# Turning step 1's hidden tiles by DMA instead of TensorE, and swapping two tile hand-offs at the end of each feed-forward network

## The chip, the cores and the metric

The kernel runs on one core of one Trainium2 chip. The metric is the device time of one execution in microseconds (us); the kernel before takes 815.2 us, the median of three runs (814.8 to 817.2).

## The reference

The reference is a trunk of two transformer layers on a sequence of 256 rows with 1024 features. Each layer is a mixer (sparse attention in layer 0, dilated attention in layer 1) followed by a SwiGLU network; each is wrapped in RMS norms and added to the residual `h`. The change lies in the two networks alone:

```python
def swiglu(h, w_gu, w_down):
    gu = h @ w_gu
    g, u = gu[..., :D_FF], gu[..., D_FF:]
    return (jax.nn.silu(g) * u) @ w_down
...
    f = swiglu(rmsnorm(h, norm_ffn_pre[i]), ffn_w_gu[i], ffn_w_down[i])
    h = h + rmsnorm(f, norm_ffn_post[i])
```

`D_FF` is 2816, the hidden width.

## The kernel before

Every product of the model is made in three matmuls on high and low parts of both operands (`three`: high by high, high by low, low by high). ScalarE (ACT) rounds a number to its high part (`split`, `xt_out`, `ht_out` on ACT), and VectorE (DVE) subtracts to get the low part (functions of the same names on DVE).

A network (`ffn(layer, n0)`) runs in `FJ` = 11 steps j = 0 to 10 over 256 hidden columns each, and the 256 rows are two tiles, m = 0 and 1. For a tile (j, m) TensorE (PE) does `gu(j, m)`, 24 matmuls of 512 columns; ACT computes the silu, DVE multiplies (`hs_step`) and leaves the hidden tile in `hs`; the tile has to be transposed; ACT and DVE split the transposed tile into `st_hi` and `st_lo` (`end_hi` and `end_lo` for step 10); PE does `down(j, m)`, 12 matmuls. There is one pair of `st` buffers, so `ht_out(j, m)` also waits until `down(j - 1, m)` has read them.

The transpose is made in one of two ways:

- by PE: `ht_turn(j, m)` issues two transposes of 128 x 128 into PSUM, and `ht_out` reads PSUM. Before the change steps 0, 1 and 10 are turned so.
- by DMA: GpSimd (POOL) splits the 32-bit words of `hs` into two planes of 16 bits (`planes`), the queue of SyncE (SP) issues a transposing DMA (`turn_planes`, to `planes_t`), POOL merges the planes into `ht`, and `ht_out` reads `ht`. `XBAR` lists what is turned so: steps 2 to 9 before the change.

All engines work in an order that is written out by hand, and each waits on counters. PE's order at a network's start is gu(0,0), gu(1,0), turn (0,0), gu(0,1), down(0,0), turn (1,0), first half of gu(1,1), turn (0,1), second half, down(0,1), and then, for each j from 2 to 9, gu(j,0), down(j-1,0), gu(j,1), down(j-1,1). Its end is gu(10,0), half of down(9,0), turn (10,0), the other half, down(10,0), gu(10,1), down(9,1) with turn (10,1) in it, down(10,1).

Weights come in pieces of 1 MB into a ring of 7 slots. SP issues the load of piece n (two DMAs of 512 KB) once piece n - 7 has been used, and a turn that is due before a piece stands in the same queue ahead of it (`turns_before`). Network 0 begins at piece 16: gu(0) is pieces 16 and 17, gu(1) 18 and 19, down(0) 20, gu(2) 21 and 22, down(1) 23, gu(3) 24 and 25, down(2) 26 and so on. POOL also issues one load of 512 KB per network, the norm gains of the network's end (`post_gain`, into `g_ffn` in network 0, `g_post` in network 1), once `h` is ready.

Of the kernel before, what the change touches and what calls it, by code (L numbers as in the profile page):

```python
# [42 lines left out]
MT = S // P  # L43
# [67 lines left out]
    return tiles  # L111


XBAR = range(2, FJ - 1)


def xbar_no(layer, j, m):

    return MT * (len(XBAR) * layer + j - XBAR[0]) + m


TILES = dil_tiles()
# [71 lines left out]
def build(nc, x, positions, norm_mix_pre, norm_mix_post, norm_ffn_pre, norm_ffn_post, ffn_w_gu,  # L194
# [3 lines left out]
    with ctx:  # L198
# [145 lines left out]

        def turn_no(layer, j, m):

            return 6 * layer + (2 * m + j if j < 2 else 4 + m)

        def ffn_order(layer, j, m):

# [6 lines left out]

        def ht_from(j, m):

            if j in XBAR:  # L360
                return ht[:, j % 2, m, :].rearrange("p (a t) -> p a t", a=2)
            return bank(6 + m, 0, 256).rearrange("p (a t) -> p a t", a=2)

# [106 lines left out]
        def _(sp):  # L470
# [6 lines left out]
            def turns_before(n):  # L477

                for layer, first in enumerate((N_FFN0, N_FFN1)):
                    for j in XBAR:  # L480
                        if n == first + 3 * j + 6:
                            turn_planes(layer, j, 0)
                        if n == first + 3 * j + 8:
                            turn_planes(layer, j, 1)

            def load(pc, *parts):

# [105 lines left out]
        def _(pool):  # L593
# [75 lines left out]
            def halves_of(t):  # L669

                return t.bitcast(U16).rearrange("p (i k) -> p k i", k=2)

            def turn_hidden(layer):

                for j in XBAR:
                    for m in range(MT):
                        at = (j % 2 * MT + m) * 512
                        pool.wait_ge(hs_ready, ffn_order(layer, j, m) + 1)
                        pool.tensor_copy(view(planes, at, [[256, 2], [1, 256]]), halves_of(hs[:, m, :]))\  # L679
                            .then_inc(planes_ready, 1)  # L680
                        pool.wait_ge(planes_turned[m], 8 * (xbar_no(layer, j, 0) + 2))
                        if j - 2 >= XBAR[0]:
                            pool.wait_ge(ht_ready, ffn_order(layer, j - 2, m) + 1)
                        pool.tensor_copy(halves_of(ht[:, j % 2, m, :]), view(planes_t, at, [[256, 2], [1, 256]]))\  # L684
                            .then_inc(ht_merged, 1)

            for b in range(1, 4):
                pool.wait_ge(h_ready[b][1], MT)
                if b != 2:
                    post_gain(b + 1, *nexts[b])  # L690
                else:

                    pool.wait_ge(h_ready[2][0], MT)
                    pool.dma_start(h_rows.rearrange("(m p) c -> p m c", m=MT), h[:, :, :]).then_inc(h_saved, 16)
                    pool.wait_ge(h_saved, 16)
                    pool.wait_ge(xt_psum[2], 2 * MT)
                    pool.wait_ge(sq_h[2], MT)
                    pool.dma_start(h[:, :, :], h_rows.rearrange("(p m) c -> p m c", m=MT)).then_inc(h_permuted, 16)

                    pool.wait_ge(proj_done[1], LAST_E)  # L700
                    post_gain(b + 1, *nexts[b])
                if b != 2:
                    turn_hidden(b // 2)
# [3 lines left out]
        def _(act):  # L707
# [273 lines left out]
            def ffn(layer, n0):  # L981
                b = 1 + 2 * layer

                def silu_step(j, m):
                    act.wait_ge(gu_done, ffn_order(layer, j, m) + 1)
                    act.activation(silu[:, m, :], bank(gu_bank(j, m), 0, 256), ACT.Silu, scale=rs[:, m:m + 1])\  # L986
                       .then_inc(silu_done, 1)

                def ht_out(j, m):
                    if j in XBAR:  # L990
                        act.wait_ge(ht_merged, xbar_no(layer, j, m) + 1)
                        if m == 0:
                            act.wait_ge(down_first, (FJ - 1) * layer + j)
                        else:
                            act.wait_ge(piece_used, n0 + 3 * j + 2)
                    else:
                        act.wait_ge(ht_psum, turn_no(layer, j, m) + 1)
                    act.activation(view(st_of(j)[0], m * P, [[S, 2], [1, P]]), ht_from(j, m), ACT.Copy)\
                       .then_inc(ht_hi, 1)

                def step(j, nx):

                    split(nx)
                    split(nx + 1, (0,))
                    silu_step(j, 0)
                    split(nx + 1, (1,))
                    split(nx + 2, (0,))
                    ht_out(j - 1, 1)
                    split(nx + 2, (1,))
                    silu_step(j, 1)  # L1010
                    ht_out(j, 0)

                gain = 2 + layer
                split(Piece(n0 + 4))
                act.wait_ge(rs_ready[b], 1)
                silu_step(0, 0)
                xt_out(b, 1, 0, gain)
                xt_out(b, 1, 1, gain)
                ht_out(0, 0)
                silu_step(1, 0)  # L1020
                h_squares(b, 1)
                split(Piece(n0 + 5))
                act.wait_ge(rs_ready[b], 2)
                silu_step(0, 1)
                ht_out(1, 0)
                split(Piece(n0 + 6))
                ht_out(0, 1)
                silu_step(1, 1)
                split(Piece(n0 + 7))
                for it in range((FJ - 3) // 2):  # L1030
                    for s in range(2):
                        step(it * 2 + (2 + s), Piece(n0 + 8 + 6 * it + 3 * s))
                j, nx = FJ - 1, Piece(n0 + 3 * FJ - 1)
                split(nx)
                ht_out(j - 1, 1)
                split(nx + 1, (0,))
                silu_step(j, 0)
                split(nx + 1, (1,))
                ht_out(j, 0)
                split(nx + 2, (0,))  # L1040
                post_squares(b + 1, 0)
                split(nx + 2, (1,))
                silu_step(j, 1)
                ht_out(j, 1)
                if layer == 0:
                    xt_out(2, 0, 0, 1)
                    xt_out(2, 0, 1, 1)
                    h_squares(2, 0)
                post_squares(b + 1, 1)
                split(n0 + FFN_PIECES + 2)  # L1050
# [162 lines left out]
        def _(dve):  # L1213
# [349 lines left out]

            def ffn(layer, n0):
                def hs_step(j, m):
                    if j - 1 in XBAR:
                        dve.wait_ge(planes_ready, xbar_no(layer, j - 1, m) + 1)
                    dve.wait_ge(silu_done, ffn_order(layer, j, m) + 1)
                    dve.scalar_tensor_tensor(hs[:, m, :], bank(gu_bank(j, m), 256, 256), rs[:, m:m + 1],  # L1569
                                             silu[:, m, :], ALU.mult, ALU.mult).then_inc(hs_ready, 1)  # L1570

                def ht_out(j, m):
                    dve.wait_ge(ht_hi, ffn_order(layer, j, m) + 1)
                    hi = view(st_of(j)[0], m * P, [[S, 2], [1, P]])
                    dve.tensor_tensor(view(st_of(j)[1], m * P, [[S, 2], [1, P]]), ht_from(j, m),
                                      hi.bitcast(F32), ALU.subtract).then_inc(ht_ready, 1)
# [19 lines left out]
                h_rs(b, 1)  # L1596
                split(Piece(n0 + 5))
                hs_step(0, 1)
                ht_out(1, 0)
                split(Piece(n0 + 6))  # L1600
                ht_out(0, 1)
                hs_step(1, 1)
                split(Piece(n0 + 7))
# [2 lines left out]
                        step(it * 2 + (2 + s), Piece(n0 + 8 + 6 * it + 3 * s))  # L1606
                j, nx = FJ - 1, Piece(n0 + 3 * FJ - 1)
                split(nx)
                ht_out(j - 1, 1)
                split(nx + 1, (0,))  # L1610
                hs_step(j, 0)
                split(nx + 1, (1,))
                ht_out(j, 0)
                split(nx + 2, (0,))
                gain_post(2 + 2 * layer, 0)
                add_post(2 + 2 * layer, 0)
                split(nx + 2, (1,))
# [161 lines left out]
        def _(pe):  # L1779
# [476 lines left out]
            def ffn(layer, n0):  # L2256
# [10 lines left out]

                def down(j, m, pc, first=False, last=False, mid=None):
                    s_hi, s_lo = st_of(j)
                    pe.wait_ge(ht_ready, ffn_order(layer, j, m) + 1)  # L2270
                    if m == 0:
                        pe.wait_ge(lo_ready, pc.halves(2))
                    for i in range(4):
# [15 lines left out]
                def step(j, pc):  # L2289

                    pe.wait_ge(hs_ready, ffn_order(layer, j - 1, 0) + 1)
                    gu(j, 0, pc)
                    down(j - 1, 0, pc + 2)
                    pe.wait_ge(hs_ready, ffn_order(layer, j - 1, 1) + 1)
                    gu(j, 1, pc, mid=(lambda: ht_turn(1, 1)) if j == 2 else None)
                    down(j - 1, 1, pc + 2)

                def need(m):
# [11 lines left out]
                ht_turn(0, 0)  # L2310
                gu(0, 1, Piece(n0), need=need(1))
                down(0, 0, Piece(n0 + 4), first=True)
                ht_turn(1, 0)
                gu(1, 1, Piece(n0 + 2), mid=lambda: ht_turn(0, 1))
                down(0, 1, Piece(n0 + 4), first=True)
                assert owed[0] == 0
# [228 lines left out]
```

## Time and profile before

| | before |
|---|---|
| time, median of 3 runs | 815.2 us (814.8 to 817.2) |
| time of the profiled execution | 814.93 us |
| its span, first to last instruction | 812.9 us |
| granted TensorE clock, mean | 0.998 of full speed |
| PE busy | 801.4 us (99%) |
| DVE, ACT, POOL busy | 511.5, 455.5, 96.7 us |

The profiled execution's time is its span and 2.0 us around it. Times of rows are us from the start of the span. Network 0 runs from 158 to about 346, network 1 from 622 to the end.

### The profile page before, as it was taken

The page shows a single profiled execution, that of the slowest core. Times are in us where ns is not written, and L with a number is a line of the kernel's source. Part 1 is how long each engine was busy: PE and PEld are TensorE (multiplying, and loading weights), DVE is VectorE, ACT ScalarE, POOL GpSimd, SP SyncE. Part 2 cuts the span into 40 slices and gives each one's busy share as a digit, 9 for nine tenths or more (in the row PEclk, how much of TensorE's full clock was granted, in tenths as well). Part 3 has the DMA queues.
Part 4 walks back from the last instruction along what each step waited for, and adds up shares of the span by engine and source line. Part 5 has one row for each costly group of instructions (what it writes and reads, how often), then busy time and mean ns, then how long its engine had stood idle before and what let it go on. Part 6 is the DMA issues. An engine that isn't in the chain of part 4 may idle for free.

```text
span 812.9 us, 11748 instructions
## 1 busy us (share of the span) xinstructions
PE 801.4 (99%) x4377; PEld 643.5 (79%) x4377; DVE 511.5 (63%) x1073; ACT 455.5 (56%) x879; POOL 96.7 (12%) x159
## 2 busy tenths in 40 slices
PE   9999999999999999999999999999999999999996
PEld 7877675788888888788877878878877888888885
DVE  5966979786646464686565665666568765555444
ACT  7836878764535353575555666555558553535331
POOL 1000005700222222000000000000000012222210
PEclk9999999999999999999999999999999999999999
DMA  9955211166986687558444535363434667767711
GB/s 318 346 186 197 88 54 53 63 223 195 234 216 191 191 244 216 170 194 273 153 160 145 167 115 197 104 206 105 156 110 142 196 226 203 207 184 238 224 32 52
DMA packets 126312, 141.69 MB, mean 174 GB/s; under 512 B 23680, under 2 KB 109744, under 8 KB 126128
## 3 DMA queue, kind: packets, MB, share of 16 engines
q1 hardware_dynamic: 125168, 136.73, 54.6%
q0 software_dynamic: 992, 4.19, 1.3%
q8 instruction: 35, 0.57, 0.3%
q14 instruction: 21, 0.17, 0.1%
q10 hardware_dynamic: 96, 0.02, 0.0%
HBM read 134.64 MB, written 2.10 MB: 168 GB/s over the span
## 4 chain that ended last, share of the span: by engine, by line
PE 83%; DMA 6%; issue 4%; POOL 3%; DVE 2%; ACT 1%; POOLq 0%; ACTq 0%; DVEq 0%
PE ps L1785 73%; PE ps L1794 6%; DMA planes_t<-planes 6%; POOL ht L684 2%; PE ps L2062 2%; PE ps L2035 2%; POOL planes L679 1%; PE ps L1847 1%; PE ps L2073 1%; ACT junk L740 0%; ACT xd_hi L728 0%; DVE w_lo L1231 0%; DVE h L1555 0%; DVE h L1561 0%; DVE tmp L1559 0%
## 5 line engine op out<-in xcount | busy, mean ns | idle before, releaser
L1231 DVE TENSOR_TENSOR w_lo<-w_raw,w_hi 128x1024 fp32r<-128x1024 f32 x240 | 288.5, 1229 | 73.3 <-ACT w_hi L719 71.0
L719 ACT ACTIVATE w_hi<-w_raw 128x1024 fp32r<-128x1024 f32 x240 | 246.1, 1061 | 2.9 <-DMA w_raw<-in_ffn_w_gu 2.7
L1785 PE MATMUL ps<-w_hi,xt_hi 128*128 128x512 f32 x472 | 188.8, 401 | 0.0
L1785 PE MATMUL ps<-w_hi,xt_lo 128*128 128x512 f32 x472 | 183.6, 390 | 0.0
L1785 PE MATMUL ps<-w_lo,xt_hi 128*128 128x512 f32 x472 | 183.0, 390 | 0.0
L1785 PE MATMUL ps<-w_hi,xd_hi 128*128 128x512 f32 x288 | 117.4, 408 | 0.2 <-DVE w_lo L1231 0.2
L1785 PE MATMUL ps<-w_hi,xd_lo 128*128 128x512 f32 x288 | 113.2, 393 | 0.0
L1785 PE MATMUL ps<-w_lo,xd_hi 128*128 128x512 f32 x288 | 112.8, 392 | 0.0
L1785 PEld LDWEIGHTS ps<-w_hi,xt_hi 128*128 128x128 f32 x472 | 88.5, 188 | 24.5 <-issue 8.2
L986 ACT ACTIVATE silu<-ps,rs 128x256 f32<-128x256 f32 x44 | 20.9, 474 | 151.2 <-PE ps L1785 151.1
L1785 PEld LDWEIGHTS ps<-w_hi,xt_lo 128*128 128x128 f32 x472 | 88.6, 188 | 18.8
L1785 PEld LDWEIGHTS ps<-w_lo,xt_hi 128*128 128x128 f32 x472 | 88.7, 188 | 16.6 <-DVE w_lo L1231 0.3
L1569 DVE SCALAR_TENSOR_TENSOR hs<-ps,rs,silu 128x256 f32<-128x256 f32 x44 | 21.2, 483 | 107.3 <-ACT silu L986 107.3
L1785 PEld LDWEIGHTS ps<-w_hi,xd_lo 128*128 128x128 f32 x288 | 54.7, 190 | 11.8
L1785 PEld LDWEIGHTS ps<-w_hi,xd_hi 128*128 128x128 f32 x288 | 54.8, 190 | 10.9 <-DVE w_lo L1231 0.4
L1785 PEld LDWEIGHTS ps<-w_lo,xd_hi 128*128 128x128 f32 x288 | 54.9, 191 | 9.8
L1785 PE MATMUL ps<-w_hi,st_hi 128*128 128x512 f32 x160 | 62.6, 391 | 0.0
L1785 PE MATMUL ps<-w_hi,st_lo 128*128 128x512 f32 x160 | 62.3, 389 | 0.0
L1785 PE MATMUL ps<-w_lo,st_hi 128*128 128x512 f32 x160 | 62.3, 389 | 0.0
L684 POOL COPY ht<-planes_t 128x512 uint16<-128x512 uint16 x32 | 37.3, 1167 | 121.1 <-DMA planes_t<-planes 121.1
L679 POOL COPY planes<-hs 128x512 uint16<-128x512 uint16 x32 | 22.8, 713 | 129.5 <-DVE hs L1569 129.5
L1785 PEld LDWEIGHTS ps<-w_hi,st_lo 128*128 128x128 f32 x160 | 30.0, 188 | 6.3
(259 smaller groups left out, 936.0 us busy)
## 6 DMA issues: line engine op xcount, KB each, us to landing
w_raw<-in_ffn_w_gu SPq DMA_DIRECT2D x88, 512.0 KB, 5.1
w_raw<-in_dil_w_in SPq DMA_DIRECT2D x72, 512.0 KB, 4.6
w_raw<-in_ffn_w_down SPq DMA_DIRECT2D x44, 512.0 KB, 4.9
w_raw<-in_nsa_w_in SPq DMA_DIRECT2D x20, 512.0 KB, 7.3
w_raw<-in_nsa_w_o SPq DMA_DIRECT2D x8, 512.0 KB, 4.7
w_raw<-in_dil_w_o SPq DMA_DIRECT2D x8, 512.0 KB, 4.4
w_k<-in_nsa_cmp_wk SPq DMA_DIRECT2D x2, 1024.0 KB, 9.1
w_raw<-in_nsa_cmp_wv SPq DMA_DIRECT2D x2, 1024.0 KB, 11.6
```

The source lines that it names most:

```text
L679: pool.tensor_copy(view(planes, at, [[256, 2], [1, 256]]), halves_of(hs[:, m, :]))\
L684: pool.tensor_copy(halves_of(ht[:, j % 2, m, :]), view(planes_t, at, [[256, 2], [1, 256]]))\
L719: act.activation(w_hi[:, n.slot, c:c + 1024], w_raw[:, n.slot, c:c + 1024], ACT.Copy)\
L986: act.activation(silu[:, m, :], bank(gu_bank(j, m), 0, 256), ACT.Silu, scale=rs[:, m:m + 1])\
L1231: dve.tensor_tensor(w_lo[:, n.slot, c:c + 1024], w_raw[:, n.slot, c:c + 1024], w_hi[:, n.slot, c:c + 1024].bitcast(F32), ALU.subtract)\
L1569: dve.scalar_tensor_tensor(hs[:, m, :], bank(gu_bank(j, m), 256, 256), rs[:, m:m + 1], silu[:, m, :], ALU.mult, ALU.mult).then_inc(hs_read ...
L1785: ins = pe.matmul(o, s, m, start=start, stop=stop, **kw)
L1794: ins = pe.transpose(ps[0:n, b, P * k:P * k + P], src, ident[:, 0:P])
L1847: pe.transpose(bank(3, 0, P), ident[:, 0:P], ident[:, 0:P])
L2035: pe.matmul(bank(score_bank(odd), 0, 2 * n), q_t[rows, hd // 2, m * P:(m + 1) * P], k_both[rows, :, hd // G, 0:n], start=True, stop=True). ...
L2062: pe.matmul(view(ps, OT_BANK * 512 + P * j, [[1, P]], p0=DH * odd, n=DH), v_nsa[:, i // (m + 1), i % (m + 1), hk * DH:(hk + 1) * DH], p_t2 ...
L2073: ins = pe.matmul(bank(OT_BANK, P * j, P), vc_bd[:, r, P * j:P * j + P], pc_t[:, 2 * r + m, :], start=False, stop=True, skip_group_check=True)
```

## The change

`XBAR` becomes a list of tiles and takes in (1, 0) and (1, 1), in both networks. With it go:

- PE's `ht_turn(1, 0)` and `ht_turn(1, 1)`; in place of the first PE only waits for `hs` of the tile. 
- POOL gets two splits and two merges more per network. The split of (1, 0) stands ahead of `post_gain`, the merge behind it.
- SP gets two turns more per network: (1, 0) ahead of piece n0 + 9 (25 in network 0), (1, 1) ahead of n0 + 11 (27).
- On ACT and DVE `ht_out(1, 0)` moves behind the split of piece n0 + 6, right ahead of `ht_out(0, 1)`.
- At the end, `ht_out(9, 1)` moves from ahead of the silu and product of (10, 0) to behind `ht_out(10, 0)` and one more half piece. The new `ht_order` numbers the two accordingly.

```diff
@@ -111,12 +111,18 @@
     return tiles
 
 
-XBAR = range(2, FJ - 1)
+XBAR = [(1, 0), (1, 1)] + [(j, m) for j in range(2, FJ - 1) for m in range(MT)]
 
 
 def xbar_no(layer, j, m):
 
-    return MT * (len(XBAR) * layer + j - XBAR[0]) + m
+    return len(XBAR) * layer + XBAR.index((j, m))
+
+
+def xbar_of(layer, j, m):
+
+    tiles = [x for x in XBAR if x[1] == m]
+    return len(tiles) * layer + tiles.index((j, m)) + 1
 
 
 TILES = dil_tiles()
...
@@ -344,7 +350,11 @@
 
         def turn_no(layer, j, m):
 
-            return 6 * layer + (2 * m + j if j < 2 else 4 + m)
+            return 4 * layer + (m if j == 0 else 2 + m)
+
+        def ht_order(layer, j, m):
+
+            return ffn_order(layer, *{(FJ - 2, 1): (FJ - 1, 0), (FJ - 1, 0): (FJ - 2, 1)}.get((j, m), (j, m)))
 
         def ffn_order(layer, j, m):
 
...
@@ -477,11 +487,9 @@
             def turns_before(n):
 
                 for layer, first in enumerate((N_FFN0, N_FFN1)):
-                    for j in XBAR:
-                        if n == first + 3 * j + 6:
-                            turn_planes(layer, j, 0)
-                        if n == first + 3 * j + 8:
-                            turn_planes(layer, j, 1)
+                    for j, m in XBAR:
+                        if n == first + 3 * j + 6 + 2 * m:
+                            turn_planes(layer, j, m)
 
             def load(pc, *parts):
 
...
@@ -670,21 +678,30 @@
 
                 return t.bitcast(U16).rearrange("p (i k) -> p k i", k=2)
 
+            def split_hidden(layer, j, m):
+
+                pool.wait_ge(hs_ready, ffn_order(layer, j, m) + 1)
+                pool.tensor_copy(view(planes, (j % 2 * MT + m) * 512, [[256, 2], [1, 256]]), halves_of(hs[:, m, :]))\
+                    .then_inc(planes_ready, 1)
+
+            def merge_hidden(layer, j, m):
+
+                pool.wait_ge(planes_turned[m], 16 * xbar_of(layer, j, m))
+                if (j - 2, m) in XBAR:
+                    pool.wait_ge(ht_ready, ht_order(layer, j - 2, m) + 1)
+                pool.tensor_copy(halves_of(ht[:, j % 2, m, :]),
+                                 view(planes_t, (j % 2 * MT + m) * 512, [[256, 2], [1, 256]])).then_inc(ht_merged, 1)
+
             def turn_hidden(layer):
 
-                for j in XBAR:
-                    for m in range(MT):
-                        at = (j % 2 * MT + m) * 512
-                        pool.wait_ge(hs_ready, ffn_order(layer, j, m) + 1)
-                        pool.tensor_copy(view(planes, at, [[256, 2], [1, 256]]), halves_of(hs[:, m, :]))\
-                            .then_inc(planes_ready, 1)
-                        pool.wait_ge(planes_turned[m], 8 * (xbar_no(layer, j, 0) + 2))
-                        if j - 2 >= XBAR[0]:
-                            pool.wait_ge(ht_ready, ffn_order(layer, j - 2, m) + 1)
-                        pool.tensor_copy(halves_of(ht[:, j % 2, m, :]), view(planes_t, at, [[256, 2], [1, 256]]))\
-                            .then_inc(ht_merged, 1)
+                merge_hidden(layer, *XBAR[0])
+                for j, m in XBAR[1:]:
+                    split_hidden(layer, j, m)
+                    merge_hidden(layer, j, m)
 
             for b in range(1, 4):
+                if b != 2:
+                    split_hidden(b // 2, *XBAR[0])
                 pool.wait_ge(h_ready[b][1], MT)
                 if b != 2:
                     post_gain(b + 1, *nexts[b])
...
@@ -987,12 +1004,10 @@
                        .then_inc(silu_done, 1)
 
                 def ht_out(j, m):
-                    if j in XBAR:
+                    if (j, m) in XBAR:
                         act.wait_ge(ht_merged, xbar_no(layer, j, m) + 1)
-                        if m == 0:
-                            act.wait_ge(down_first, (FJ - 1) * layer + j)
-                        else:
-                            act.wait_ge(piece_used, n0 + 3 * j + 2)
+                        if j:
+                            act.wait_ge(*((piece_used, n0 + 3 * j + 2) if m else (down_first, (FJ - 1) * layer + j)))
                     else:
                         act.wait_ge(ht_psum, turn_no(layer, j, m) + 1)
                     act.activation(view(st_of(j)[0], m * P, [[S, 2], [1, P]]), ht_from(j, m), ACT.Copy)\
...
@@ -1022,8 +1037,8 @@
                 split(Piece(n0 + 5))
                 act.wait_ge(rs_ready[b], 2)
                 silu_step(0, 1)
+                split(Piece(n0 + 6))
                 ht_out(1, 0)
-                split(Piece(n0 + 6))
                 ht_out(0, 1)
                 silu_step(1, 1)
                 split(Piece(n0 + 7))
...
@@ -1032,12 +1047,12 @@
                         step(it * 2 + (2 + s), Piece(n0 + 8 + 6 * it + 3 * s))
                 j, nx = FJ - 1, Piece(n0 + 3 * FJ - 1)
                 split(nx)
-                ht_out(j - 1, 1)
                 split(nx + 1, (0,))
                 silu_step(j, 0)
                 split(nx + 1, (1,))
                 ht_out(j, 0)
                 split(nx + 2, (0,))
+                ht_out(j - 1, 1)
                 post_squares(b + 1, 0)
                 split(nx + 2, (1,))
                 silu_step(j, 1)
...
@@ -1563,14 +1578,14 @@
 
             def ffn(layer, n0):
                 def hs_step(j, m):
-                    if j - 1 in XBAR:
+                    if (j - 1, m) in XBAR:
                         dve.wait_ge(planes_ready, xbar_no(layer, j - 1, m) + 1)
                     dve.wait_ge(silu_done, ffn_order(layer, j, m) + 1)
                     dve.scalar_tensor_tensor(hs[:, m, :], bank(gu_bank(j, m), 256, 256), rs[:, m:m + 1],
                                              silu[:, m, :], ALU.mult, ALU.mult).then_inc(hs_ready, 1)
 
                 def ht_out(j, m):
-                    dve.wait_ge(ht_hi, ffn_order(layer, j, m) + 1)
+                    dve.wait_ge(ht_hi, ht_order(layer, j, m) + 1)
                     hi = view(st_of(j)[0], m * P, [[S, 2], [1, P]])
                     dve.tensor_tensor(view(st_of(j)[1], m * P, [[S, 2], [1, P]]), ht_from(j, m),
                                       hi.bitcast(F32), ALU.subtract).then_inc(ht_ready, 1)
...
@@ -1596,8 +1611,8 @@
                 h_rs(b, 1)
                 split(Piece(n0 + 5))
                 hs_step(0, 1)
+                split(Piece(n0 + 6))
                 ht_out(1, 0)
-                split(Piece(n0 + 6))
                 ht_out(0, 1)
                 hs_step(1, 1)
                 split(Piece(n0 + 7))
...
@@ -1606,12 +1621,12 @@
                         step(it * 2 + (2 + s), Piece(n0 + 8 + 6 * it + 3 * s))
                 j, nx = FJ - 1, Piece(n0 + 3 * FJ - 1)
                 split(nx)
-                ht_out(j - 1, 1)
                 split(nx + 1, (0,))
                 hs_step(j, 0)
                 split(nx + 1, (1,))
                 ht_out(j, 0)
                 split(nx + 2, (0,))
+                ht_out(j - 1, 1)
                 gain_post(2 + 2 * layer, 0)
                 add_post(2 + 2 * layer, 0)
                 split(nx + 2, (1,))
...
@@ -2267,7 +2282,7 @@
 
                 def down(j, m, pc, first=False, last=False, mid=None):
                     s_hi, s_lo = st_of(j)
-                    pe.wait_ge(ht_ready, ffn_order(layer, j, m) + 1)
+                    pe.wait_ge(ht_ready, ht_order(layer, j, m) + 1)
                     if m == 0:
                         pe.wait_ge(lo_ready, pc.halves(2))
                     for i in range(4):
...
@@ -2310,7 +2325,7 @@
                 ht_turn(0, 0)
                 gu(0, 1, Piece(n0), need=need(1))
                 down(0, 0, Piece(n0 + 4), first=True)
-                ht_turn(1, 0)
+                pe.wait_ge(hs_ready, ffn_order(layer, 1, 0) + 1)
                 gu(1, 1, Piece(n0 + 2), mid=lambda: ht_turn(0, 1))
                 down(0, 1, Piece(n0 + 4), first=True)
                 assert owed[0] == 0
```

ACT before at the start of network 0, from the silu of (0, 1) to that of (1, 1); `w_hi` rows are half pieces of weights, and the three tiles are (0, 1)'s silu, (1, 0)'s and (0, 1)'s high parts, (1, 1)'s silu:

```order
L986 ACTIVATE silu<-ps,rs 128x256
L998 ACTIVATE st_hi<-ps 128x2x128
L719 ACTIVATE w_hi<-w_raw 128x1024 x2
L998 ACTIVATE st_hi<-ps 128x2x128
L986 ACTIVATE silu<-ps,rs 128x256
```

ACT in the changed kernel:

```order
L1003 ACTIVATE silu<-ps,rs 128x256
L736 ACTIVATE w_hi<-w_raw 128x1024 x2
L1013 ACTIVATE st_hi<-ht 128x2x128
L1013 ACTIVATE st_hi<-ps 128x2x128
L1003 ACTIVATE silu<-ps,rs 128x256
```

Tile (1, 0) is read from `ht` instead of PSUM, and it now stands behind all four half pieces, directly ahead of (0, 1). DVE's low parts moved in the same way.

POOL before at the start of network 0 (`mask_dil` is the last of the masks for layer 1, `planes` a split, `ht` a merge):

```order
L665 COPY mask_dil<-mask_dil 128x128
L634 DMA g_ffn<-in_norm_ffn_post 128x1024
L679 COPY planes<-hs 128x512
L684 COPY ht<-planes_t 128x2x256
L679 COPY planes<-hs 128x512
```

POOL in the changed kernel:

```order
L673 COPY mask_dil<-mask_dil 128x128
L684 COPY planes<-hs 128x512
L642 DMA g_ffn<-in_norm_ffn_post 128x1024
L692 COPY ht<-planes_t 128x2x256
L684 COPY planes<-hs 128x512
L692 COPY ht<-planes_t 128x2x256
L684 COPY planes<-hs 128x512
```

The split of (1, 0) now stands ahead of the gains' load, and its merge behind it; the split and merge of (1, 1) follow.

ACT before at the end of network 0, from the silu of (9, 1):

```order
L986 ACTIVATE silu<-ps,rs 128x256
L998 ACTIVATE st_hi<-ht 128x2x128
L719 ACTIVATE w_hi<-w_raw 128x1024 x2
L998 ACTIVATE st_hi<-ht 128x2x128
L719 ACTIVATE w_hi<-w_raw 128x1024
L986 ACTIVATE silu<-ps,rs 128x256
L719 ACTIVATE w_hi<-w_raw 128x1024
L998 ACTIVATE end_hi<-ps 128x2x128
L719 ACTIVATE w_hi<-w_raw 128x1024
```

ACT in the changed kernel:

```order
L1003 ACTIVATE silu<-ps,rs 128x256
L1013 ACTIVATE st_hi<-ht 128x2x128
L736 ACTIVATE w_hi<-w_raw 128x1024 x3
L1003 ACTIVATE silu<-ps,rs 128x256
L736 ACTIVATE w_hi<-w_raw 128x1024
L1013 ACTIVATE end_hi<-ps 128x2x128
L736 ACTIVATE w_hi<-w_raw 128x1024
L1013 ACTIVATE st_hi<-ht 128x2x128
L757 ACTIVATE junk,ssq<-ps 128x512 x2
```

The high part of (9, 1) was the row behind the first two half pieces, ahead of the silu of (10, 0); it is now behind that of (10, 0), which is `end_hi`, and one more half piece. On DVE the low parts and the product moved alike.

## Rows read from the trace of the kernel before

**Rows 1.** The page: span, PE, the DMA queues of SP (q1) and POOL (q0).

```profile
span 812.9 us, 11748 instructions
...
PE 801.4 (99%) x4377; PEld 643.5 (79%) x4377; DVE 511.5 (63%) x1073; ACT 455.5 (56%) x879; POOL 96.7 (12%) x159
...
q0 software_dynamic: 992, 4.19, 1.3%
```

**Rows 2.** Waits of PE: engine line <- waited for: us, times, longest.

```profile
PE ps L1794 <- DVE hs L1569: 1.5, 1, 1.5
```

**Rows 3.** Timeline, PE, network 0 start: start, us, instruction.

```profile
177.06 0.39 PE L1785 MATMUL ps<-w_hi,st_hi 128*128 128x512 f32 x1
...
179.78 0.38 PE L1794 MATMUL ps<-ident,hs 128*128 128x128 f32 x2
...
182.75 0.38 PE L1794 MATMUL ps<-ident,hs 128*128 128x128 f32 x2
...
185.72 0.39 PE L1785 MATMUL ps<-w_hi,st_hi 128*128 128x512 f32 x1
```

**Rows 4.** Timeline, SP queue, networks 0 and 1.

```profile
177.47 6.39 SPq L493 DMA_DIRECT2D w_raw<-in_ffn_w_gu  x4
...
219.03 0.82 SPq L493 DMA_DIRECT2D w_raw<-in_ffn_w_down  x2
...
641.40 0.93 SPq L493 DMA_DIRECT2D w_raw<-in_ffn_w_gu  x2
```

**Rows 5.** Instructions of `planes_t`: issue of a turn to its landing.

```profile
DMA to landing us min/median/max: 2.4/2.7/6.3
```

**Rows 6.** Stretches: busy us by engine, clock, DMA share, GB/s.

```profile
176.00:182.00 6.00, 6.00 (x29) 4.95 (x28) 4.36 (x11) 2.28 (x4) 0.00 (x0) 1.00 0.94 322
182.00:184.00 2.00, 2.00 (x12) 1.62 (x11) 2.00 (x3) 0.86 (x2) 0.00 (x0) 1.00 0.12 37
```

**Rows 7.** Timeline, POOL: gains load, a merge, the slowest split.

```profile
168.35 0.55 POOL L634 DMA_DIRECT2D g_ffn<-in_norm_ffn_post  x1 [6.90 <-DVE h L1561]
...
225.74 0.76 POOL L684 COPY ht<-planes_t 128x512 uint16<-128x512 uint16 x1 [5.06 <-DMA planes_t<-planes]
...
676.09 1.68 POOL L679 COPY planes<-hs 128x512 uint16<-128x512 uint16 x1 [2.11 <-DVE hs L1569]
```

**Rows 8.** Timeline, DVE, network 0 start: hs (1, 0) and what follows.

```profile
172.57 0.48 DVE L1569 SCALAR_TENSOR_TENSOR hs<-ps,rs,silu 128x256 f32<-128x256 f32 x1
172.97 2.35 DVE L1231 TENSOR_TENSOR w_lo<-w_raw,w_hi 128x1024 fp32r<-128x1024 f32 x2
```

**Rows 9.** Timeline, network 0 end, PE.

```profile
324.47 0.39 PE L1785 MATMUL ps<-w_hi,xt_lo 128*128 128x512 f32 x1
...
327.67 0.44 PE L1794 MATMUL ps<-ident,hs 128*128 128x128 f32 x2 [1.46 <-DVE hs L1569]
...
329.34 0.40 PE L1785 MATMUL ps<-w_hi,end_hi 128*128 128x512 f32 x1
```

**Rows 10.** Timeline, network 0 end, ACT.

```profile
324.60 0.42 ACT L998 ACTIVATE st_hi<-ht 128x256 fp32r<-128x256 f32 x1 [5.18 <-POOL ht L684]
...
325.87 0.45 ACT L986 ACTIVATE silu<-ps,rs 128x256 f32<-128x256 f32 x1
326.23 1.04 ACT L719 ACTIVATE w_hi<-w_raw 128x1024 fp32r<-128x1024 f32 x1
```

**Rows 11.** Timeline, network 0 end, DVE.

```profile
325.05 0.42 DVE L1575 TENSOR_TENSOR st_lo<-ht,st_hi 128x256 fp32r<-128x256 f32 x1 [4.19 <-ACT st_hi L998]
...
327.53 1.21 DVE L1231 TENSOR_TENSOR w_lo<-w_raw,w_hi 128x1024 fp32r<-128x1024 f32 x1
328.67 0.42 DVE L1575 TENSOR_TENSOR end_lo<-ps,end_hi 128x256 fp32r<-128x256 f32 x1
```

**Rows 12.** Timeline, network 1 end, ACT.

```profile
788.85 0.47 ACT L986 ACTIVATE silu<-ps,rs 128x256 f32<-128x256 f32 x1 [2.57 <-PE ps L1785]
```

**Rows 13.** Timeline, network 1 end, PE.

```profile
790.01 0.39 PE L1794 MATMUL ps<-ident,hs 128*128 128x128 f32 x2
```

More of the change, by code:

```diff
@@ L989, in ht_out @@
                 def ht_out(j, m):
-                    if j in XBAR:
+                    if (j, m) in XBAR:
                         act.wait_ge(ht_merged, xbar_no(layer, j, m) + 1)
-                        if m == 0:
-                            act.wait_ge(down_first, (FJ - 1) * layer + j)
-                        else:
-                            act.wait_ge(piece_used, n0 + 3 * j + 2)
+                        if j:
+                            act.wait_ge(*((piece_used, n0 + 3 * j + 2) if m else (down_first, (FJ - 1) * layer + j)))
                     else:
@@ L2294, in step @@
                     pe.wait_ge(hs_ready, ffn_order(layer, j - 1, 1) + 1)
-                    gu(j, 1, pc, mid=(lambda: ht_turn(1, 1)) if j == 2 else None)
+                    gu(j, 1, pc)
                     down(j - 1, 1, pc + 2)
```

## The prediction

> **What bounds the kernel now.** I read the page first: of a span of 812.9 us PE is busy 801.4, 99% [rows 1]. Whatever the change does, it counts only as PE time removed or as a wait of PE removed or added. Then PE's waits: in either network there is one that is worth anything, 1.5 us for `hs` [rows 2]. Then the timeline at the two places that the change touches: where does PE stand still, and how much room has each hand-off that is re-routed?
>
> The one wait is at the end of network 0. PE wants to turn (10, 0) and starts at 327.67 after an idle 1.46 [rows 9]. The cause is one queue further on: ACT waited 5.18 us for POOL's merge of (9, 1), did that tile at 324.60, then a half piece, and only at 325.87 the silu of (10, 0) [rows 10]. The last matmul of gu(10, 0) starts at 324.47 [rows 9]; had ACT been free, the silu could have started about 0.4 later, 324.9. In network 1 the merge is in time: the silu starts at 788.85 and PE turns at 790.01 without a wait [rows 12, 13].
>
> **The change, part by part. (a) Transposes that PE no longer makes.** From 177.06 to 179.78 PE starts 12 matmuls, 2.72 us, or 0.227 each. From one turn to the next, 179.78 to 182.75, it starts a pair of transposes and 12 matmuls, 2.97 us; the next such stretch, to 185.72, is 2.97 too [rows 3]. A pair costs 0.25. Two pairs in each of two networks: 1.0 us less.
>
> **(b) The swap at the end.** Behind a silu PE's turn can follow in 790.01 - 788.85 = 1.16 [rows 12, 13]. With the silu at 324.9 that is 326.06, and PE's own place for the turn, behind gu's last matmul and six of down(9, 0), is 324.47 + 7 x 0.227 = 326.06 too [rows 9]. So all of 327.67 - 326.06 = 1.61 us goes. A little comes back: the half piece behind the silu starts on ACT 0.36 later, 325.26, and DVE took it 1.30 after ACT before, with `hs` in its way [rows 10, 11]; a half piece takes ACT 1.04, so DVE can have it at about 326.3, and holds it for 1.14 (327.53 to 328.67) [rows 11], until 327.5. Only then comes `end_lo`, 0.42, ready at 327.95 with 0.05 for the hand-over. PE wants it 1.67 after the turn (327.67 to 329.34) [rows 9], at 327.73. About 0.2 is lost again: gain 1.4 us, between 1.2 and 1.6. The displaced tile (9, 1) costs ACT and DVE the same 0.42 each somewhat later; it is needed only after down(10, 0) and gu(10, 1), 36 matmuls or 8 us, and both engines wait there. Network 1 gains nothing, as nothing waited.
>
> **(c) What replaces the transposes.** For (1, 1) there is room: `hs` is there about one us after gu(1, 1), and down(1, 1) comes after down(0, 1), gu(2, 0), down(1, 0) and gu(2, 1), 72 matmuls or 16 us; a turn has landed within 6.3 us of its issue at worst [rows 5]. ACT and DVE take the tile at the same place as before. Cost nothing. SP stands at most about half a us longer ahead of piece 27, which is needed steps later.
>
> For (1, 0) the tile itself also has time: down(1, 0) is 36 matmuls behind. But `ht_out(1, 0)` stands ahead of `ht_out(0, 1)` on ACT and on DVE, and (0, 1) is needed at down(0, 1), which starts at 185.72 before and, one pair earlier, at 185.47 now [rows 3]. So ACT waiting for the merge of (1, 0) makes PE wait. When is that merge?
>
> - `hs` of (1, 0) is ready at 172.57 + 0.48 = 173.05 [rows 8]. POOL's split then runs beside two of DVE's `w_lo`, 2.35 us [rows 8]; the one split that ran so took 1.68 [rows 7]. Planes are ready by 174.8 at the latest.
> - SP does not come to the turn before it has issued piece 24, which waits for the end of gu(0, 1): 177.47 [rows 4]. Its two DMAs take it 0.8 to 0.9, so the turn is issued at 178.3. This, not POOL, sets the time.
> - The turn's packets lie behind piece 24 in the same queue. The stretch from 176 to 182 has a DMA share of 0.94, the next two us 0.12 [rows 6]: piece 24 ends near 182.2. The nearest case in the trace is the turn of (3, 0): the load ahead of it was issued at 219.03 and POOL's merge began at 225.74, 6.7 later [rows 4, 7]. By that the merge of (1, 0) begins at 177.47 + 6.7 = 184.2. Bounds: not before 182.8, half a us after the queue runs empty, and not after 178.3 + 6.3 = 184.6 by the slowest landing [rows 5], but for the next point.
> - The split now delays the gains' load. POOL issued it at 168.35 [rows 7], and now about 6.5 us later, into the busy stretch. Eight loads of this queue take 1.3% of 812.9 us, 1.3 us each [rows 1]. In 176 to 182 the queue has 0.4 free, so up to 0.9 us more lie ahead of the turn, or nothing, if it is through before piece 24. Nothing follows the turn at once, as something did behind that of (3, 0), which helps; I let the two cancel and keep 184.2.
>
> A merge without DVE beside it takes 0.76 [rows 7], to 184.96. Then ACT starts, DVE starts 0.45 after it and takes 0.42 [rows 10, 11], and the second tile comes 0.37 behind the first; with 0.05 for each hand-over PE can start down(0, 1) 1.35 after the merge, at 186.3. It wants to at 185.47: **a new wait of 0.85 us.** Its point of decision is a merge that begins at 183.35. In network 1 the same load is issued at 641.40 [rows 4], 463.93 later, and the network runs alike, so the same wait: 1.7 us in all, between 0 and 4.3 (merge at 185.5, that is 184.6 + 0.9).
>
> In the Trainium skill, "DMA: Bandwidth & Descriptors", section "Queues, rings and completion order", each DMA engine takes a ring's descriptors in order and goes round between the queues by packets. The first half is what the lateness of (3, 0)'s turn shows. By the second half the gains' load, which has a queue of its own, takes its share ahead of the turn, which speaks against this change; the sum would go up by as much as 1.8 us, both networks together.
>
> **Sum**, against the profiled execution of 814.93 us (span 812.9 and 2.0 around it; the median of three runs is 815.2): - 1.0 - 1.4 + 1.7 = - 0.7, so **814.2 us**.
>
> **The rivals.**
>
> 1. *The turn is in time.* If the merge begins by 183.35 nothing waits, and the time is 814.93 - 2.4 = 812.5. For it: the DMA queue is nearly empty from 182 on [rows 6], and a turn alone lands 2.4 after its issue [rows 5]. Against it: the case of (3, 0).
> 2. *Slower: the gains' load and piece 24 both lie ahead, and the turn lands as late as any.* The merge begins at 184.6 + 1.3 = 185.9 or beyond, PE waits 2.6 us per network and more, and the time is 814.93 - 2.4 + 5.2 = 817.7. It turns slower than before at all from a wait of 1.2, a merge beginning at 184.55; it is over 0.3% slower from 2.6. For it: the 6.3 did happen [rows 5]. Against it: it was one of 32, and both networks would need it.
> 3. *The swap does little*, because DVE's half piece and `end_lo` keep PE waiting where `hs` did. Gain of (b) 0.4 in place of 1.4: 815.2. For it: by my sum DVE is late there by 0.2 already, and a half piece is 1.14. Against it: PE's place and the new time of the silu fit to 0.1.
>
> **How the numbers follow.** A measurement of this kernel can tell about 0.3%, 2.4 us, from no change. Forecast (waits of 0.4 to 2 us per network, swap as computed) 0.55, 814.2; rival 1 0.22, 812.5; rival 2 0.10, 817.7; rival 3 0.13, 815.2. Range: from rival 1 with all of the swap's 1.6, 812.3, to the upper bound of the new wait, 814.93 - 2.4 + 4.3 = 816.8; that leaves out rival 2 and part of the rest. Rival 1 ends right at 0.3% below the median, so faster gets most of it: 0.19. Slower gets rival 2: 0.09. Same 0.72.
>
> **What would show it.** (a) Four pairs fewer of PE transposes from `hs`, 8 in place of 12. (b) No idle ahead of PE's turn of (10, 0) in network 0; perhaps 0.2 ahead of the first `end_hi` matmul. (c) An idle of PE ahead of down(0, 1), 0.4 to 2 us, with ACT waiting for POOL's `ht` right before, in both networks; the first merge beginning 6 to 8 us after piece 24's issue; the gains' load near 175. What would make it wrong: a merge that is through by 184.1, or one that begins after 185.9; or a wait in the middle steps that I have not seen, as a half piece of weights that comes late behind the added turns.

## The result, and the profile after

The changed kernel takes 817.77 us, the median of 20 runs, where the kernel before takes 814.63 on the same chips: slower by a ratio of 1.003, 95% interval 1.0024 to 1.0037. The 20 times are not spread evenly. Nine lie between 815.5 and 816.7 (mean 816.1), eleven between 817.6 and 818.5 (mean 818.2), so the median stands in the upper group and its distance from before, 3.1 us, is more than that ratio says, which is the ratio of the means. The profiled execution is one of the lower group, 816.38 us.

The page of the changed kernel, span and PE:

```profile
span 814.4 us, 11756 instructions
...
PE 800.6 (98%) x4369; PEld 641.9 (79%) x4369; DVE 511.8 (63%) x1073; ACT 454.9 (56%) x879; POOL 103.9 (13%) x167
```

PE is busy 0.8 us less than before [rows 1] and the span is 1.5 longer, so there are new waits. The waits of PE:

```profile
PE ps L1800 <- DVE st_lo L1590: 3.5, 2, 2.3
...
PE ps L1800 <- ACT w_hi L736: 0.3, 1, 0.3
```

The 1.5 us for `hs` [rows 2] are gone, and two waits for `st_lo` have come, 3.5 us together, the longer 2.3. (The 0.3 for `w_hi` lie at 9 us, long before the networks, and have nothing to do with the change.) PE's timeline shows where: at the start of network 0, at its end, and at the start of network 1 (start, us, instruction, idle and what ended it):

```profile
179.29 0.39 PE L1800 MATMUL ps<-w_hi,st_lo 128*128 128x512 f32 x1
...
182.24 0.38 PE L1809 MATMUL ps<-ident,hs 128*128 128x128 f32 x2
...
187.70 0.50 PE L1800 MATMUL ps<-w_hi,st_hi 128*128 128x512 f32 x1 [2.31 <-DVE st_lo L1590]
...
327.93 0.40 PE L1809 MATMUL ps<-ident,hs 128*128 128x128 f32 x2
...
329.84 0.50 PE L1800 MATMUL ps<-w_hi,end_hi 128*128 128x512 f32 x1
...
647.00 0.38 PE L1809 MATMUL ps<-ident,hs 128*128 128x128 f32 x2
...
651.32 0.50 PE L1800 MATMUL ps<-w_hi,st_hi 128*128 128x512 f32 x1 [1.17 <-DVE st_lo L1590]
```

The matmul of 179.29 is the last of down(0, 0), and half of gu(1, 1) follows it without a turn; the only turn is that of (0, 1), at 182.24. Twelve matmuls after it, 2.97 us as before [rows 3], down(0, 1) would start at 185.21. It starts at 187.70: 2.5 us lost. In network 1 it would start at 649.97 and does at 651.32: 1.35 lost. At the end of network 0 PE turns (10, 0) without an idle, where it had 1.46 [rows 9], and `end_hi` comes 1.91 behind the turn instead of 1.67. With the prediction's 1.0 for the transposes and 1.4 for the swap taken off, 3.8 us lost make + 1.4; the spans differ by 1.5.

Behind the wait, ACT at the start of network 0:

```profile
186.44 0.42 ACT L1013 ACTIVATE st_hi<-ht 128x256 fp32r<-128x256 f32 x1 [7.01 <-POOL ht L692]
186.76 0.36 ACT L1013 ACTIVATE st_hi<-ps 128x256 fp32r<-128x256 f32 x1
```

It takes (1, 0) from `ht` once POOL has merged it, after 7 us of idling, and (0, 1), which has been lying in PSUM since 182.6, right behind it. POOL's rows in network 0, the gains' load and the split of (1, 1) among them, and the merge of (1, 0) in network 1; then the pair of DVE's `w_lo` beside which the first split runs:

```profile
172.84 1.54 POOL L684 COPY planes<-hs 128x512 uint16<-128x512 uint16 x1 [11.98 <-DVE hs L1584]
174.33 0.55 POOL L642 DMA_DIRECT2D g_ffn<-in_norm_ffn_post  x1
185.66 0.75 POOL L692 COPY ht<-planes_t 128x512 uint16<-128x512 uint16 x1 [10.78 <-DMA planes_t<-planes]
188.10 0.61 POOL L684 COPY planes<-hs 128x512 uint16<-128x512 uint16 x1 [1.69 <-DVE hs L1584]
...
649.26 0.76 POOL L692 COPY ht<-planes_t 128x512 uint16<-128x512 uint16 x1 [9.65 <-DMA planes_t<-planes]
```

```profile
172.69 2.77 DVE L1246 TENSOR_TENSOR w_lo<-w_raw,w_hi 128x1024 fp32r<-128x1024 f32 x2
```

and SP's queue, with the load of piece 24, the turn, and the load of piece 24's counterpart in network 1:

```profile
177.22 0.93 SPq L501 DMA_DIRECT2D w_raw<-in_ffn_w_gu  x2
178.19 1.38 SPq L484 DMA_TRANSPOSE planes_t<-planes  x1
...
641.97 0.93 SPq L501 DMA_DIRECT2D w_raw<-in_ffn_w_gu  x2
```

The split, the load and the issue of the turn fall within about 0.5 us of where the working put them. The merge does not: it begins at 185.66, 8.4 us after the load ahead of it was issued, where I took 6.7 from the turn of (3, 0) [rows 4, 7]; it is also 0.2 behind the upper bound of 185.5, which took 6.3 us for the slowest landing of a turn, where the slowest here takes 7.4. In network 1 it is 649.26 - 641.97 = 7.3. The DMA traffic (share and GB/s are the last two columns) shows that there is more in the way:

```profile
176.00:182.00 6.00, 6.00 (x28) 4.97 (x27) 5.83 (x12) 2.37 (x3) 0.00 (x0) 1.00 0.97 335
182.00:184.00 2.00, 2.00 (x11) 1.63 (x10) 0.05 (x1) 0.00 (x0) 0.00 (x0) 1.00 1.70 277
```

In 182 to 184, where before the queue had run empty and 37 GB/s were moved [rows 6], there are now 277 GB/s. What of it belongs to the gains' load, what to the turn itself and what to piece 25, which is issued at 182.44, these rows can't tell; the third experiment below takes the load out.

### The profile page after: what moved, and what is told of

Read it like the earlier page. It is cut to its first block, busy times and chain, and to the rows that moved or that the text cites. A ratio compares the mean times of both kernels' runs of the same rounds, so it can differ in the third digit from the quotient of the medians.

```text
span 814.4 us, 11756 instructions
## 1 busy us (share of the span) xinstructions
PE 800.6 (98%) x4369; PEld 641.9 (79%) x4369; DVE 511.8 (63%) x1073; ACT 454.9 (56%) x879; POOL 103.9 (13%) x167
## 4 chain that ended last, share of the span: by engine, by line
PE 94%; DVE 2%; DMA 2%; ACT 1%; issue 1%; POOL 0%; SPq 0%; ACTq 0%; POOLq 0%
PE ps L1800 83%; PE ps L1809 6%; DMA planes_t<-planes 2%; PE ps L2077 2%; PE ps L2050 2%; PE ps L2088 1%; PE ps L1862 1%; ACT junk L757 0%; DVE w_lo L1246 0%; ACT xd_hi L745 0%; ACT w_hi L736 0%; ACT probs_b L908 0%; SPq L501 0%; DVE st_lo L1590 0%; POOL ht L692 0%
## 5 line engine op out<-in xcount | busy, mean ns | idle before, releaser
L692 POOL COPY ht<-planes_t 128x512 uint16<-128x512 uint16 x36 | 41.8, 1162 | 154.5 <-DMA planes_t<-planes 154.5
L684 POOL COPY planes<-hs 128x512 uint16<-128x512 uint16 x36 | 26.0, 722 | 140.2 <-DVE hs L1584 140.2
L1800 PEld LDWEIGHTS ps<-w_hi,st_hi 128*128 128x128 f32 x160 | 30.0, 188 | 10.3 <-DVE st_lo L1590 4.3
```

The costliest lines, as they stand in the source:

```text
L684: pool.tensor_copy(view(planes, (j % 2 * MT + m) * 512, [[256, 2], [1, 256]]), halves_of(hs[:, m, :]))\
L1800: ins = pe.matmul(o, s, m, start=start, stop=stop, **kw)
```

## The experiments

Eight kernels ran, in two sets on two chips, each set beside the kernel before. That took 814.73 us beside the swap alone, the DMA part alone, the gains' load first and the turn one piece earlier, and 814.90 beside the other four; every ratio is against the kernel before of the same set. The theory from here on: the whole loss is the late turn of (1, 0), which stands behind piece 24 and the gains' load, and makes PE wait because (0, 1) stands behind (1, 0) on ACT and DVE.

**The swap alone.** The kernel before, with only the end's order changed on ACT and on DVE (and the counters that go with it):

```diff
                 split(nx)
-                ht_out(j - 1, 1)
                 split(nx + 1, (0,))
                 silu_step(j, 0)
                 split(nx + 1, (1,))
                 ht_out(j, 0)
                 split(nx + 2, (0,))
+                ht_out(j - 1, 1)
```

> The kernel before with the second part of the change alone: the high and low parts of (9, 1) behind those of (10, 0). Theory A (the loss is all at the start of the networks, the swap works as computed): 1.4 us less than before, about 813.2 on a chip where before takes 814.6, and no idle of PE ahead of its turn of (10, 0). Rival (the swap does little, or costs something further on): 814.4 or more.

Measured: 812.99 us, ratio 0.9981 (0.9973 to 0.999). The timeline of PE at the end of network 0:

```profile
325.82 0.39 PE L1789 MATMUL ps<-w_hi,st_lo 128*128 128x512 f32 x1
326.05 0.39 PE L1798 MATMUL ps<-ident,hs 128*128 128x128 f32 x2
...
327.96 0.50 PE L1789 MATMUL ps<-w_hi,end_hi 128*128 128x512 f32 x1
```

The turn starts at 326.05, its own place behind the matmul of 325.82, 1.62 earlier than before [rows 9]. `end_hi` follows 1.91 later instead of 1.67, so 1.4 is left in the trace, and 1.7 in the medians. The swap does what it was computed to do; where the 0.3 between trace and medians come from is not shown.

**The DMA part alone.** The changed kernel with the end put back; the diff is the one above, reversed.

> The changed kernel with the second part undone: step 1 by DMA, the end as before. Theory A: the changed kernel and 1.4 us more, so a median near 819.2 and single executions between 817.4 and 820. Rival (both parts are needed for the loss): the same as the changed kernel or less.

Measured: 818.97 us, ratio 1.0049 (1.0038 to 1.0061), in two groups as well, three times 817.6 to 818.4 and three times 819.6 to 820.0. The two parts add up when group is held against group: 817.9 and 819.8 are the means here, 816.1 and 818.2 those of the changed kernel, lower by about 1.7 in both, and the swap alone brought 1.7. So the loss needs only this part.

**The gains' load first.** In the changed kernel:

```diff
             for b in range(1, 4):
-                if b != 2:
-                    split_hidden(b // 2, *XBAR[0])
                 pool.wait_ge(h_ready[b][1], MT)
                 if b != 2:
                     post_gain(b + 1, *nexts[b])
+                    split_hidden(b // 2, *XBAR[0])
```

> The changed kernel, but POOL issues the gains' load ahead of the split of (1, 0), as before. Theory A1 (the gains' load, moved into the busy stretch, is what puts the turn behind 185): the merge of (1, 0) begins near 184.0 in network 0 instead of 185.66, PE waits 0.4 to 0.9 us per network, time 813.2 to 814.2. Theory A2 (piece 24 alone is what the turn queues behind): PE's waits stay at 1.2 to 2.5 us per network, time 816 to 818.

Measured: 814.41 us (813.71 to 815.08 is one group, no second one), ratio 0.9994 (0.9986 to 1.0003), 0.2 above the expected times and below those of the rival. POOL's timeline:

```profile
168.35 0.55 POOL L642 DMA_DIRECT2D g_ffn<-in_norm_ffn_post  x1 [7.23 <-DVE h L1575]
173.11 1.53 POOL L684 COPY planes<-hs 128x512 uint16<-128x512 uint16 x1 [4.21 <-DVE hs L1583]
184.33 0.77 POOL L692 COPY ht<-planes_t 128x512 uint16<-128x512 uint16 x1 [9.69 <-DMA planes_t<-planes]
```

The load is issued at 168.35 as before, the split where it was, and the merge begins at 184.33, 6.9 us after piece 24's issue at 177.46. The stretch that moved 277 GB/s moves 117:

```profile
182.00:184.00 2.00, 2.00 (x11) 1.62 (x10) 0.30 (x1) 0.00 (x0) 0.00 (x0) 1.00 0.93 117
```

PE in networks 0 and 1:

```profile
186.40 0.50 PE L1799 MATMUL ps<-w_hi,st_hi 128*128 128x512 f32 x1 [0.78 <-DVE st_lo L1589]
...
649.59 0.50 PE L1799 MATMUL ps<-w_hi,st_hi 128*128 128x512 f32 x1 [0.74 <-DVE st_lo L1589]
```

The idle is 0.78 and 0.74, and down(0, 1) starts 0.94 and 0.92 late (3.91 and 3.89 after the turn of (0, 1), at 182.49 and 645.70, in place of 2.97). From piece 24's issue to the merge it is 6.9 us in both networks, where the changed kernel had 8.4 and 7.3. So the load of 512 KB was worth 1.5 us in network 0, about the 1.3 that the prediction took for its transfer, and 0.4 in network 1; why so much less there stays open. What is left, 0.9 us twice, is the turn's place behind piece 24, by the next experiments. With 1.9 us of loss in place of 3.8 the kernel comes out level with the one before.

**The turn one piece earlier.** In the changed kernel:

```diff
                     for j, m in XBAR:
-                        if n == first + 3 * j + 6 + 2 * m:
+                        if n == first + 3 * j + 6 + 2 * m - ((j, m) == (1, 0)):
                             turn_planes(layer, j, m)
```

> The changed kernel, but SP issues the turn of (1, 0) one piece earlier, ahead of piece 24 (n0 + 8), right behind piece 23. Theory A (the turn queues behind piece 24 in SP's queue): the turn is issued near 175.1 and merged before 182, PE has no wait ahead of down(0, 1), and the time is 812.2. Rival B (the added turns cost by making weights late or through contention of POOL and DVE, wherever they stand): still 816 or more, with waits elsewhere.

Measured: 812.54 us, ratio 0.9972 (0.9961 to 0.9983). SP's queue and POOL's merge:

```profile
173.78 0.82 SPq L501 DMA_DIRECT2D w_raw<-in_ffn_w_down  x2
174.64 1.72 SPq L484 DMA_TRANSPOSE planes_t<-planes  x1
176.73 6.14 SPq L501 DMA_DIRECT2D w_raw<-in_ffn_w_gu  x4
```

```profile
182.86 0.76 POOL L692 COPY ht<-planes_t 128x512 uint16<-128x512 uint16 x1 [8.45 <-DMA planes_t<-planes]
```

```profile
184.92 0.50 PE L1800 MATMUL ps<-w_hi,st_hi 128*128 128x512 f32 x1
```

Now the turn is issued at 174.64 and piece 24 behind it. The merge begins at 182.86, not before 182 as I expected: the gains' load and piece 23 are still ahead, and piece 24 follows closely. That is just enough: down(0, 1) starts at 184.92, 0.2 late (3.16 after the turn of (0, 1)), and in network 1 on its place. No wait of PE for `st_lo` is left.

**The order of the two tiles.** In the changed kernel, on ACT and DVE, with the counters:

```diff
                 split(Piece(n0 + 6))
+                ht_out(0, 1)
                 ht_out(1, 0)
-                ht_out(0, 1)
```

> The changed kernel, but ACT and DVE take the parts of (0, 1) ahead of those of (1, 0) at a network's start. Theory A (the turn of (1, 0) is late, and what makes PE wait is only that (0, 1) stands behind it): the merge begins as late as in the changed kernel, 185.4 or so, PE has no wait ahead of down(0, 1), time 812.2 to 812.6. Rival: PE waits for something else that the late merge or the DMA traffic holds up, and the time is 814 or more.

Measured: 812.04 us, ratio 0.9967 (0.9954 to 0.9979), the lowest median here, though the intervals of the other two repairs of this wait (the turn earlier, 0.9972, and both repairs of the queue, 0.9970) overlap with it. ACT and PE:

```profile
182.29 0.38 ACT L1014 ACTIVATE st_hi<-ps 128x256 fp32r<-128x256 f32 x1 [3.23 <-PE ps L1810]
185.95 0.42 ACT L1014 ACTIVATE st_hi<-ht 128x256 fp32r<-128x256 f32 x1 [3.28 <-POOL ht L693]
```

```profile
181.87 0.38 PE L1810 MATMUL ps<-ident,hs 128*128 128x128 f32 x2
...
184.84 0.39 PE L1801 MATMUL ps<-w_hi,st_hi 128*128 128x512 f32 x1
```

The turn is as late as ever, ACT gets (1, 0) only at 185.95. But (0, 1) went at 182.29, and down(0, 1) starts at 184.84, 2.97 behind the turn. The lateness of the tile (1, 0) costs nothing; what stood behind it did. Held against the swap alone, which gained 1.7 us, the 2.9 gained here leave 1.1 for the transposes that PE no longer makes, where 1.0 was computed.

**Both repairs of the queue.** The turn early and the gains' load first, the two diffs above together.

> The changed kernel with the turn of (1, 0) ahead of piece 24 and with the gains' load ahead of the split. Theory A: the earlier turn alone already removed PE's wait, so 812.5 again, only the merge begins earlier than 182.9. Rival (the gains' load costs something by itself, by contention with POOL or DVE): 811.5 to 812.0.

Measured: 812.29 us, ratio 0.9970 (0.9959 to 0.9982), the same as with the turn early alone. The merge begins at 181.89 instead of 182.86, as expected. From the issue of the turn to the merge it is 6.5 and 4.9 us in networks 0 and 1, where it was 8.2 and 6.9 with the gains' load beside it: 1.7 and 2.0 for the load, this time in both networks. Held against the gains' load first alone, 814.41, the earlier turn has taken the remaining 0.9 us twice.

**The changed kernel again**, for the two groups of times.

> The changed kernel itself, for a second profile. Its 20 times lie in two groups, 815.5 to 816.7 and 817.6 to 818.5. Theory C (after the long wait of network 0 TensorE is granted the lower clock for 3.4 us, which costs 1.7 us, in about half of the executions): a profile whose time lies in the upper group shows a stretch near 188 at a clock of 0.5, one of the lower group shows 1.00 there; both have the same two waits. Rival D (the second group is a later landing of the turn): a profile of the upper group shows waits larger by 2 us and the clock at 1.00.

Measured: 816.25 us, ratio 1.002 (1.0011 to 1.0029), eight times between 815.4 and 816.6 and three of 817.7 to 818.5; the profile is of one of 817.69. Its waits are those of the first profile, 3.5 us in two, so the second group is no later landing. Stretches around the longer one (busy us of PE, PEld, DVE, ACT, POOL; granted clock; DMA share; GB/s):

```profile
184.00:187.40 3.40, 0.93 (x5) 0.42 (x3) 0.80 (x3) 1.25 (x4) 0.74 (x1) 1.00 0.93 285
187.40:188.80 1.40, 1.38 (x6) 1.14 (x7) 0.97 (x2) 1.40 (x2) 0.61 (x1) 1.00 0.20 61
188.80:192.20 3.40, 3.40 (x10) 2.71 (x9) 3.40 (x4) 3.14 (x4) 0.00 (x0) 0.53 0.93 308
```

and PE in them:

```profile
187.42 0.50 PE L1800 MATMUL ps<-w_hi,st_hi 128*128 128x512 f32 x1 [2.48 <-DVE st_lo L1590]
187.76 0.40 PE L1800 MATMUL ps<-w_lo,st_hi 128*128 128x512 f32 x1
...
188.93 0.58 PE L1800 MATMUL ps<-w_hi,st_hi 128*128 128x512 f32 x1
189.31 0.63 PE L1800 MATMUL ps<-w_lo,st_hi 128*128 128x512 f32 x1
189.73 0.63 PE L1800 MATMUL ps<-w_hi,st_lo 128*128 128x512 f32 x1
...
192.29 0.44 PE L1800 MATMUL ps<-w_hi,xt_lo 128*128 128x512 f32 x1
```

After the wait PE runs at its usual 0.23 from matmul to matmul until 188.9, and then at 0.43 until 192.3, with a granted clock near half, the lower level of 1.2 GHz in place of 2.4. 3.4 us at half speed are 1.7 us lost, which is the distance of the groups' means, 816.1 and 818.2, to within 0.4, and of the two profiled executions, 816.38 and 817.69, to within 0.4. In the profile of the lower group the clock stays at 1.00 until the last 3 us of the program, behind the same wait too:

```profile
189.10:192.50 3.40, 3.40 (x17) 2.79 (x16) 3.40 (x4) 3.13 (x4) 0.00 (x0) 1.00 0.92 293
```

The mean granted clock on record for each of the 20 executions splits them alike: 0.998 in all nine of the lower group, 0.996 in all eleven of the upper, and 3.4 us at half the clock out of 816 are 0.002. The profile of the DMA part alone, 820.04 us, has such a stretch too:

```profile
187.91 0.79 PE L1800 MATMUL ps<-w_hi,st_hi 128*128 128x512 f32 x1 [2.26 <-DVE st_lo L1590]
```

```profile
187.90:191.30 3.40, 3.39 (x8) 2.72 (x9) 2.97 (x4) 3.40 (x4) 0.61 (x1) 0.52 0.58 156
```

There the mean clock doesn't tell the two groups apart (0.997 in five of six), so for that kernel the cause of the groups rests on this one profile. And a low clock is not bound to these waits alone: the kernel before, which has none of them, had two executions of 816.2, one in each set, with a mean clock of 0.995.

**The turn one piece later.** The changed kernel with the sign of the early turn's edit reversed.

> The changed kernel, but SP issues the turn of (1, 0) one piece later, behind piece 25. Theory A (the queue ahead of the turn sets the wait): the turn is issued at 183.4, merged near 190, and PE waits 5 to 7 us in each network. Theory C (a long wait of PE is followed by 3.4 us at the lower clock): now in nearly all executions and in both networks, 1.7 us each, so 826 to 829 in all with one group of times. Rival D: waits alone, 823 to 825.

Measured: 827.61 us, ratio 1.016 (1.0146 to 1.0174), one group, 827.3 to 828.6. PE at the two starts, and the stretches around them:

```profile
190.65 0.80 PE L1800 MATMUL ps<-w_hi,st_hi 128*128 128x512 f32 x1 [5.62 <-DVE st_lo L1590]
...
660.96 0.80 PE L1800 MATMUL ps<-w_hi,st_hi 128*128 128x512 f32 x1 [5.11 <-DVE st_lo L1590]
```

```profile
186.00:190.60 4.60, 0.00 (x0) 0.00 (x0) 0.77 (x3) 1.22 (x4) 0.74 (x1) 0.90 0.43 103
190.60:197.40 6.80, 6.75 (x18) 5.32 (x19) 6.26 (x6) 4.56 (x5) 0.67 (x2) 0.56 0.60 175
...
661.00:664.40 3.40, 3.40 (x9) 2.68 (x10) 2.97 (x4) 3.40 (x4) 0.61 (x1) 0.53 0.46 119
```

Two waits of 5.6 and 5.1 us, and with both the lower clock: it falls before PE works again (the stretch up to 190.60 has a mean of 0.90 with PE idle, and 658 to 661 in network 1 one of 0.96), and in the two stretches behind it takes (1 - 0.56) x 6.8 + (1 - 0.53) x 3.4 = 4.6 us, where I had expected 3.4. Down(0, 1) starts 5.8 and 5.3 us late, 8.75 and 8.26 after the turns of (0, 1) at 181.90 and 652.70 in place of 2.97. 812.0, the time without any of these waits, and 11.1 and 4.6 make 827.7; the waits alone would make 823.1.

## Why the prediction was wrong

- *Transposes, - 1.0.* Right: half of gu(1, 1) begins without a pair, the pair that is left takes what it did, and the medians give 1.1.
- *The swap, - 1.4.* Right in its mechanism and in its size, 1.4 in the trace and 1.7 in the medians. Rival 3, that it does little, is out.
- *The way of (1, 0).* The mechanism was right as far as the issue of the turn, and again from the merge on: `ht_out(0, 1)` waits behind (1, 0), SP's turn is issued right behind piece 24 at 178.2, POOL's split takes 1.54 beside DVE, and down(0, 1) follows the merge's end by 187.70 - 186.41 = 1.29 where 1.35 was computed.
- *"I let the two cancel and keep 184.2"* is the step that failed. It set the delay that the gains' load adds at nothing, against an advantage for which no row gave a size. The analogue itself was good: without the gains' load in the way the merge begins at 184.33, and PE loses 0.94 where I computed 0.85. But the load did not cancel against anything. It cost 1.5 us in network 0 and 0.4 in network 1, and PE lost 2.5 and 1.35 us instead of 0.85 twice: 3.8 in place of 1.7. That puts 816.3 in place of 814.2. In the Trainium skill, "DMA: Bandwidth & Descriptors", section "Queues, rings and completion order", a DMA engine goes round between its queues by packets. The 1.5 and 0.4 us agree with that in kind: a load in another queue delayed one that was waiting. I had weighed this at up to 1.8 us for both networks and left it out of the sum, and it was 1.9. (The "eight loads" behind that estimate are six DMAs with the bytes of eight; the 1.3 us per 512 KB stand.)
- *A cost that was not in the sum at all:* the lower clock after the longer wait, 1.7 us, in 11 of 20 executions and 3 of 11. It lifts the median of the 20 from the lower group, whose 816.1 lie within the range, into the upper, 817.8 and above it. With the gains' load out of the way the wait is 0.9 us, and no second group of times was seen; with the load and without the clock the time stays in the range, but slower than before instead of faster. I had put a price on a wait as its own length.

Rival 2 had this mechanism, with 2.6 us in each network; the runs have 2.5 in one, 1.35 in the other, and the clock on top. The time, 817.8, is where rival 2 put it, but that its number fits is chance: its two waits of 2.6 were too much for network 1, and the clock, which it did not have, made up for it. I gave it one chance in ten.

## What to carry to other kernels

When a hand-off is moved to a slower way, look at what stands behind it in the order of each engine that takes it, and put the tile with the earlier deadline first; here that turns a change that loses 1.4 to 3.1 us, by how many executions fall into the upper group, into one that gains 2.9, without making the transfer any faster. When an edit delays a load, however idle its queue, ask what it will meet where it now goes. And a wait of an engine that was never idle may cost more than its length: read the granted clock of the stretch behind it.

## What the runs showed of the hardware

Waits of about 0.8 us of PE, twice, left its clock at the full level in the profile and the times in one group, and behind the shorter wait of network 1, 1.05 to 1.17 us in three profiles, the clock stayed full as well. One of 2.3 to 2.5 us was followed by 3.4 us at half the clock in some executions and not in others: 11 of 20 and 3 of 11 by their times, beginning 1.5 us after the end of the wait in one profile and with its end in another. With waits of 5.1 and 5.6 us the clock fell each time before the wait was over, and what it cost behind the two was 4.6 us together. Why one execution falls and the next does not stays open. A POOL copy that starts beside two of DVE's `w_lo` took 1.54 us in place of the 0.61 of the next one, and DVE's two took 2.77 in place of 2.35 [rows 8].
